# Odd layer of a two-block transformer: normalisation of scores ahead of weight splits, compression weight tiles between projection jobs, last three projection jobs one tile a step

### What does this kernel compute?

```python
h = _rmsnorm(x, norm_g[layer])
proj = jnp.einsum('bsd,de->bse', h, o_w_in[i])
(q_c, kc_, vc_, ks_, vs_, kw_, vw_, g_c, z_c, q_d, k_d, v_d, z_d) = _split(proj, ODD_SIZES)
qc = _rmsnorm(_split_heads(q_c, N_HEADS), c_qnorm_g[i])
gates = jax.nn.sigmoid(g_c).reshape(bsz, slen, 3, N_HEADS)
o_c = _nsa_attention(...)      # compressed, selected and window attention, mixed by the gates
y_c = _merge_heads(o_c) * jax.nn.silu(z_c)
o_d = _banded_attention(qd, kd, vd, slopes, SWA_WINDOW, d_sinks[i])
y_d = _merge_heads(o_d) * jax.nn.silu(z_d)
y = jnp.concatenate([y_c, y_d], axis=-1)
x = x + jnp.einsum('bse,ed->bsd', y, w_out[layer])

def _compress(x, pos, w1, b1, w2, b2):           # keys and values of the compressed attention
    blocks = x[:, :, idx] + pos                  # 15 overlapping blocks of 32 tokens
    hid = jax.nn.silu(flat(blocks) @ w1 + b1)    # w1: 2048 x 256, four weight tiles each for k and v
    return hid @ w2 + b2
```

### What does the change do?

Three things move, and no arithmetic is added or left out. (1) In the odd layer's attention VectorE normalises the scores of pair s-1 before the hook of step s and no longer after it. (2) The four tiles of the key compression come into the stream one at a time between the tiles of jobs 2 to 5, and TensorE uses each after the job ahead of it; ScalarE's copy of their sum and the fold follow two jobs later. (3) Jobs 11, 12 and 13 are cut into their two tiles, which run in steps 5 and 6, 8 and 9, 10 and 11 (before: both tiles in steps 5, 7 and 9). The PSUM banks of four jobs and the jobs that each waits for are set anew, the places of the out projection's rows are turned, and the split of the first two rows moves to later steps.

```diff
--- before.py
+++ after.py
@@ -196,8 +196,9 @@
     w1 = lambda a: list(a.reshape(4, 4, P, 256).transpose(0, 2, 1, 3).reshape(4, P, D))
     wk, wv = w1(x["c_k_w1"][0]), w1(x["c_v_w1"][0])
     qd = tiles_of(paired(s(9), 1), 0, 4)
-    u = [twice(s(1), 0), twice(s(1), 1), twice(s(2), 0), twice(s(2), 1)]
-    u += qd[:2] + wk + qd[2:] + [one(s(10)), one(s(4)), one(s(6)), one(s(11)), one(gates)] + wv
+    u = [twice(s(1), 0), twice(s(1), 1), twice(s(2), 0), twice(s(2), 1), wk[0]]
+    u += qd[:2] + [wk[1]] + qd[2:] + [wk[2], one(s(10)), wk[3]]
+    u += [one(s(4)), one(s(6)), one(s(11)), one(gates)] + wv
     u += [one(s(3)), one(s(5))] + tiles_of(paired(s(0), 1), 0, 4)
     u += tiles_of(paired(s(8), 1), 0, 4) + tiles_of(paired(s(12), 1), 0, 4)
     wo = x["w_out"][1]
@@ -300,14 +301,16 @@
     if kind == "even":
         return [F(i) for i in range(0, 16, 2)] + [K(16, 0), K(16, 1)] + [F(i) for i in range(20, 28, 2)]
     if kind == "odd":
-        return [F(0), F(2), F(4), F(10), F(12, 1), K(13, 0), K(13, 1)] + [F(i) for i in range(21, 35, 2)]
+        return [F(0), F(2), F(5), F(8), F(11, 1), K(13, 0), K(13, 1)] + [F(i) for i in range(21, 35, 2)]
     return [F(i) for i in range(0, 18, 2)] + [K(18, 0), K(18, 1), F(22), F(24)]
 
 
 WOUT = {"even": (28, EVEN_OUT), "odd": (35, EVEN_OUT), "mix": (26, EVEN_OUT)}
 Y_GROUPS = {"even": [(4, 5), (5, 6), (6, 7), (7, 8), (0, 2), (2, 4)], "odd": [(4, 6), (6, 8), (0, 1), (1, 2), (2, 3), (3, 4)],
             "mix": [(4, 6), (6, 8), (0, 2), (2, 4)]}
-ODD_BANKS = [0, 1, 2, 3, 0, 1, 2, 3, 3, 3, 3, 2, 2, 3]
+ODD_BANKS = [0, 1, 2, 3, 0, 1, 2, 1, 3, 3, 3, 2, 3, 2]
+ODD_WAITS = {4: 1, 5: 2, 6: 3, 7: 6, 8: 4, 9: 9, 10: 10, 11: 7, 12: 11, 13: 12}
+COMPRESSION_TILES = ((4, 7, 10, 12), (17, 18, 19, 20))
 HEADNORMS = {"even": [(4, 512), (5, 512), (6, 512), (7, 512)],
              "odd": [(2, 512), (3, 512), (4, 256), (7, 512), (8, 512), (9, 512)]}
 
@@ -326,7 +329,7 @@
     return tiles, last, ready
 
 
-SPLIT_HOLD = {"odd": {2: 8, 4: 13, 5: 15, 6: 15}}
+SPLIT_HOLD = {"odd": {2: 9, 4: 13, 5: 15, 6: 15}}
 SPLIT = {kind: split_plan(kind) for kind in ("even", "odd", "mix")}
 PHASES = []
 _tr = _jb = _ff = _hn = 0
@@ -458,9 +461,9 @@
         YH = rounded[:, OUT_AT:OUT_AT + KT * T].rearrange("p (k t) -> p k t", k=KT)
         ROW_AT = (OUT_AT + 2 * D, OUT_AT + 4 * D, 4 * D)
 
-        def row_of(part, i):
-
-            o = ROW_AT[i % len(ROW_AT)] + part * D
+        def row_of(kind, part, i):
+
+            o = ROW_AT[(i + (2 if kind == "odd" else 0)) % len(ROW_AT)] + part * D
             return rounded[:, o:o + D]
 
         HTt = arena[:, SPLIT_END:SPLIT_END + KT * T].rearrange("p (k t) -> p k t", k=KT)
@@ -748,14 +751,16 @@
                     ins = pe.matmul(out, w[a], x[b], start=(start and i == 0), stop=(stop and i == 2))
                 return ins
 
-            def job(kind, tile0, jb0, n):
+            def job(kind, tile0, jb0, n, only=None):
 
                 first, tiles, tt = jobs_of(kind)[n]
                 b = job_bank(kind, n)
                 phase = [p[2] for p in PHASES].index(tile0)
                 q = SPLIT[kind][0].index(first)
-                if kind == "odd" and n >= 7:
-                    pe.wait_ge(sem("job_out"), jb0 + n)
+                if only == 1:
+                    pass
+                elif kind == "odd" and n in ODD_WAITS:
+                    pe.wait_ge(sem("job_out"), jb0 + ODD_WAITS[n])
                 elif n >= 4:
                     pe.wait_ge(sem("job_out"), jb0 + n - 3)
 
@@ -764,9 +769,9 @@
                     pe.wait_ge(sem("tile_lo"), tiles_before(phase) + q + i)
 
                 if n:
-                    is_split(tiles)
+                    is_split(tiles if only is None else only + 1)
                 if tt is None:
-                    for i in range(tiles):
+                    for i in range(tiles) if only is None else (only,):
                         if n == 0:
                             is_split(i + 1)
                         u = (q + i) % RING
@@ -785,7 +790,8 @@
                             ins = three_passes(PS[:, b, i * P:(i + r) * P], (Hh[:, k, cols], Hl[:, k, cols]),
                                                (Wh[:, u:u + r, k, :], Wl[:, u:u + r, k, :]), k == 0, k == KT - 1)
                         i += r
-                ins.then_inc(sem("job_made"), 1)
+                if only != 0:
+                    ins.then_inc(sem("job_made"), 1)
 
             def headnorm(kind, hn0, i, bank):
 
@@ -860,7 +866,7 @@
                     for t in range(NTT):
                         y = [a[:, k, t * P:(t + 1) * P] for a in (YH, YL)]
                         for half in range(2):
-                            w = [row_of(part, i)[:, half * 512:(half + 1) * 512] for part in range(2)]
+                            w = [row_of(kind, part, i)[:, half * 512:(half + 1) * 512] for part in range(2)]
                             ins = three_passes(PS[:, 2 * t + half, :], y, w, i == 0, i == 7)
                             if i == 7:
                                 ins.then_inc(sem("acc_made"), 1)
@@ -911,15 +917,15 @@
 
             def odd_layer(tile0, jb0, hn0, n):
                 base = tile0
-                J = lambda i: job("odd", tile0, jb0, i)
-
-                def compress(kv):
+                J = lambda i, only=None: job("odd", tile0, jb0, i, only)
+
+                def compress(kv, parts=range(4)):
 
                     pe.wait_ge(sem("r_made"), kv + 1)
                     if kv:
                         pe.wait_ge(sem("quarters_copied"), 1)
-                    for i in range(4):
-                        tile = base + (6, 17)[kv] + i
+                    for i in parts:
+                        tile = base + COMPRESSION_TILES[kv][i]
                         tile_ready(tile)
                         w = unit(tile).rearrange("p a b -> p (a b)")
                         for quarter in range(4):
@@ -945,12 +951,15 @@
 
                 J(0)
                 J(1)
+                compress(0, (0,))
                 J(2)
-                compress(0)
+                compress(0, (1,))
                 J(3)
+                compress(0, (2,))
                 J(4)
+                compress(0, (3,))
+                J(5)
                 folded(0)
-                J(5)
                 J(6)
                 headnorm("odd", hn0, 0, 5)
                 headnorm("odd", hn0, 1, 7)
@@ -1022,14 +1031,16 @@
                         compressed_scores()
                     elif s == 5:
                         pe.wait_ge(sem("sc_passed"), 1)
-                        J(11)
+                        J(11, 0)
                     elif s == 6:
                         compressed_turned()
-                    elif s == 7:
-                        J(12)
-                    elif s == 9:
-                        pe.wait_ge(sem("pct_copied"), 1)
-                        J(13)
+                        J(11, 1)
+                    elif s in (8, 9):
+                        if s == 8:
+                            pe.wait_ge(sem("pct_copied"), 1)
+                        J(12, s - 8)
+                    elif s in (10, 11):
+                        J(13, s - 10)
 
                 pe.wait_ge(sem("qk_made"), 4 + 3)
                 pe.wait_ge(sem("quarters_copied"), 2)
@@ -1433,7 +1444,7 @@
                 act.wait_ge(*loaded(tile))
                 if i >= 3:
                     act.wait_ge(sem("row_used"), 5 * outs_before(n)[0] + i - 2)
-                act.activation(row_of(0, i), slot_of(tile), ACT.Copy).then_inc(sem("row_hi"), 1)
+                act.activation(row_of(kind, 0, i), slot_of(tile), ACT.Copy).then_inc(sem("row_hi"), 1)
 
             def y_hi(n, g):
                 lo, hi = Y_GROUPS[PHASES[n][0]][g]
@@ -1554,20 +1565,23 @@
 
                 both_halves(0)
                 both_halves(1)
+                def values_and_gates(n):
+                    ps = job_made(jb0, n)
+                    act.activation(V[:, n - 5, 0:SPAN], ps[:, 0:SPAN], ACT.Copy)
+                    act.activation(gates[:, n - 5, :], ps[:, SPAN:SPAN + 24], ACT.Copy).then_inc(sem("job_out"), 1)
+
                 square_and_copy(jb0, hn0, 2, 0, flat(Q2[:, 0:2, :]))
-                quarters_copied(0)
                 square_and_copy(jb0, hn0, 3, 1, flat(Q2[:, 2:4, :]))
                 square_and_copy(jb0, hn0, 4, 2, KD, T)
+                quarters_copied(0)
                 act.preload_act_table(ACT.Silu)
+                values_and_gates(5)
                 act.wait_ge(sem("hid_made"), 1)
                 for ht in range(2):
                     ins = act.activation(hidk[:, ht, :], PS[:, 6, 32 * ht:32 * ht + 2 * NCMP], ACT.Silu,
                                          bias=par("k_b1", ht, 1))
                 ins.then_inc(sem("hid_out"), 1)
-                for n in range(5, 7):
-                    ps = job_made(jb0, n)
-                    act.activation(V[:, n - 5, 0:SPAN], ps[:, 0:SPAN], ACT.Copy)
```

(44 more changed lines are left out.)

### What did one profiled run look like?

One profiled execution on the slowest core, in us unless ns is written; L12 is line 12 of the kernel. 1 busy time (PEld: TensorE's weight loads), 2 busy tenths in 40 slices (PEclk: granted clock), 3 DMA queues, 4 the chain that ended last, 5 costly groups with the idle time before them and its releaser, 6 DMA issues.

```text
span 1487.4 us, 27462 instructions
## 1 busy us (share of the span) xinstructions
PE 1411.8 (95%) x10610; PEld 1212.6 (82%) x10610; DVE 957.8 (64%) x1439; ACT 790.3 (53%) x1272; POOL 9.9 (1%) x23
## 2 busy tenths in 40 slices
PE   6998998889999999999999999999999999999998
PEld 6986786767888889978788887888879988688886
DVE  4977637766666576756766666666576846766565
ACT  5455556555555565523655556555565532655554
POOL 1000000000000000000000000000000000000000
PEclk9999998989999999989999999999999999999999
DMA  8632463125655554301455564655545401366551
GB/s 326 236 117 64 154 234 115 58 71 185 199 181 188 193 175 152 114 3 59 170 189 197 179 192 167 208 181 190 191 151 188 143 2 34 126 212 196 184 188 66
DMA packets 62639, 229.73 MB, mean 154 GB/s; under 512 B 6992, under 2 KB 6992, under 8 KB 62304
## 3 DMA queue, kind: packets, MB, share of 16 engines
q1 hardware_dynamic: 60624, 219.71, 44.1%
q0 software_dynamic: 1936, 8.89, 1.8%
HBM read 227.53 MB, written 1.05 MB: 154 GB/s over the span
## 4 chain that ended last, share of the span: by engine, by line
PE 84%; DVE 8%; ACT 6%; issue 1%; DMA 1%; DVEq 0%; SPq 0%; ACTq 0%; PEldq 0%
PE PS L1054 22%; PE PS L748 22%; PE PS L1068 16%; PE PS L1056 11%; DVE w_lo L1872 1%; ACT arena L1402 1%; PE PS L1223 1%; PE PS L1255 1%; PE PS L1261 1%; DVE out_operands L1894 1%; DVE x_res L1909 1%; PE PS L736 1%; PE PS L1205 1%; PE PS L848 1%; ACT arena L1488 1%
## 5 line engine op out<-in xcount | busy, mean ns | idle before, releaser
L1054 PE MATMUL PS<-hT_both,w_hi 128*128 128x512 f32 x1408 | 502.7, 399 | 2.9 <-DVE hT_both L1861 2.9
L1056 PE MATMUL PS<-hT_both,w_lo 128*128 128x256 f32 x1408 | 396.0, 281 | 0.0
L1054 PEld LDWEIGHTS PS<-hT_both,w_hi 128*128 128x128 f32 x1408 | 265.6, 189 | 69.0 <-issue 4.1
L748 PE MATMUL PS<-hT_both,w_hi 128*128 128x256 f32 x1456 | 269.2, 287 | 6.6 <-DVE hT_both L1861 3.0
L1056 PEld LDWEIGHTS PS<-hT_both,w_lo 128*128 128x128 f32 x1408 | 266.9, 190 | 3.1
L748 PEld LDWEIGHTS PS<-hT_both,w_hi 128*128 128x128 f32 x1456 | 229.8, 194 | 11.2 <-issue 8.5
L748 PE MATMUL PS<-hT_both,w_lo 128*128 128x256 f32 x728 | 207.4, 285 | 0.0
L2153 DVE TENSOR_TENSOR w_lo<-weight_ring,w_hi 128x1024 fp32r<-128x1024 f32 x176 | 207.2, 1220 | 0.0
L2159 DVE TENSOR_TENSOR w_lo<-weight_ring,w_hi 128x1024 fp32r<-128x1024 f32 x88 | 107.9, 1226 | 124.0 <-ACT w_hi L1645 124.0
L1636 ACT ACTIVATE w_hi<-weight_ring 128x1024 fp32r<-128x1024 f32 x176 | 175.4, 1045 | 0.0
L1872 DVE TENSOR_TENSOR w_lo<-weight_ring,w_hi 128x1024 fp32r<-128x1024 f32 x107 | 126.1, 1220 | 52.9 <-ACT w_hi L1426 52.6
(11 more groups left out here) (289 smaller groups left out, 1790.8 us busy)
## 6 DMA issues: line engine op xcount, KB each, us to landing
weight_ring<-in_stream SPq DMA_DIRECT2D x411, 512.0 KB, 4.4
norm_gain<-in_gains_in POOLq DMA_DIRECT2D x9, 512.0 KB, 4.1
consts<-in_csts POOLq DMA_DIRECT2D x1, 1864.0 KB, 9.8
arena<-in_taps_in SPq DMA_DIRECT2D x4, 384.0 KB, 3.8
arena<-in_bias_in POOLq DMA_DIRECT2D x1, 1152.0 KB, 12.4
x_res<-in_x_in SPq DMA_DIRECT2D x2, 512.0 KB, 4.1
lora<-in_lora_in POOLq DMA_DIRECT2D x2, 512.0 KB, 3.8
x_out<-yT SPq DMA_DIRECT2D x2, 512.0 KB, 2.6
```

The costliest lines, as they stand in the source:

```text
L748: ins = pe.matmul(out, w[a], x[b], start=(start and i == 0), stop=(stop and i == 2))
L1054: pe.matmul(PS[:, b, :], Wh[:, u, k, :], HT2[:, k], start=(k == 0), stop=(k == KT - 1), skip_group_check=True)
L1056: ins = pe.matmul(PS[:, b, 0:T], Wl[:, u, k, :], Hh[:, k, :], start=False, stop=(k == KT - 1), skip_group_check=True)
```

### What were the times without the change?

| | before |
|---|---|
| median of 3 runs | 1493.2 us (1490.09 to 1500.03) |
| profiled execution, its time | 1489.16 us |
| profiled execution, span | 1487.4 us |
| TensorE matmul busy | 1411.8 us, 95% |
| VectorE busy | 957.8 us, 64% |
| ScalarE busy | 790.3 us, 53% |
| mean granted TensorE clock | 0.977 |
| mean DMA rate | 154 GB/s |

### Faster or slower?

The edit hardly moved the run time (-0.49%).

The change gained half a per cent: 1486.87 us (1484.25 to 1488.29, 7 runs) against 1493.2 us (1490.09 to 1500.79, 7 runs), a ratio of 0.9951 with a 95% interval of 0.993 to 0.9972.

What follows compares the result with a forecast made beforehand. TensorE, busy for 95% of the span, was taken to bound the kernel; 4.5 + 2.5 + 1.5 - 0.5 = 8 us off 1493.2 us gave 1485 us, with a range of 1478 to 1493 us at 8 in 10.

Steps and rivals of the forecast that it cites:

- The normalisation ahead of the hook: In the odd layer's attention, TensorE's 8.7 us of waits for normalised scores should fall to about 4: gain about 4.5 us.
- The drain: Behind the last pair, up to the half-clock start of the out projection: stays, as the last pairs' chain is unchanged.
- The compression in pieces: Key compression tiles spread out: the 2.0 us wait for a weight split mostly goes; about 2.5 us gain together with the banks.
- The new banks: New PSUM bank order takes most of TensorE's 2.0 us wait for a bank; about 2.5 us gain together with the compression.
- Single tiles in steps 10 and 11: From 297 to 315 us TensorE is idle 3.6 of 18 us; job tiles there fill about half: 1.5 us gain.
- row 1's split: Split of an out projection row, now in the drain: takes back about 0.5 us.

### Why the total was right and its parts were not

The main cause of the gain is VectorE's order: in each step of the attention (one pair of heads) the scores are normalised ahead of VectorE's other work, the weight splits, the compressed softmax and the out projection's row splits. With that edit alone in the kernel before, the odd layer took 150.5 us up to its out projection instead of 155.4 us, and with it alone taken out of the changed kernel the layer took 155.5 us instead of 152.0 us; the whole program took 0.9957 (0.9934 to 0.9979) of before's time with the order alone and 0.9993 (0.9974 to 1.0011) with the other parts alone. Of the other two parts neither gained: each cost some 0.8 us beside the new order, in single traces. The forecast of 1485 us lay 1.9 us from the measured 1486.87 us, but its sum of 8 us was twice the 4.0 us by which the two profiled spans differ, and several of its terms were wrong. (A job is a projection of one to four weight tiles into one bank of PSUM; jobs 8 to 13 run inside the attention.)

- **The normalisation ahead of the hook (VectorE's other work of the step), forecast at 4.5 us from shorter waits for normalised scores.** Right as the mechanism and near in size, the size partly by luck: 4.9 us alone, of which 2.9 us by the end of step 6 and 2.0 us in the drain, where nothing was forecast; 3.5 us beside the other parts. Where the time comes from was partly missed. Of the 8.7 us of waits, the longest, 3.2 us in step 1, gave nothing: after the change TensorE waits 3.2 us for ScalarE's copy of job 9, a few instructions on. The 1.3 us of step 4 didn't show either: at job 11's start, right behind it, the kernels were level (103.7 and 103.6 us). The gain up to step 6 came with the wait of 2.9 us in step 5, where the normalisation had stood behind 2.9 us of VectorE's waiting for ScalarE, two splits of 2.4 us together and the compressed softmax, and where VectorE so had time to spare. The forecast had judged that by one window around step 1, in which VectorE was busy for 7.91 of 12 us. The Trainium skill says in the page "Perfetto Trace Analysis", section "Optimization Strategy", to find the gaps of the limiting engine, name what releases each, and make those dependencies start sooner. The trace agrees for the gap of 2.9 us and shows the limit of it for that of 3.2 us, which only changed its releaser.
- **The drain (the steps in which the pairs run out), forecast to stay as it was.** This step failed. Between step 10's end and the out projection the kernel before took 13.4 us and with the order changed 11.3 us; with the order changed in steps 11 to 14 alone, 11.4 us. VectorE's other work in the drain includes the splits of the out projection's first two rows; one of them, 1.13 us, stood on before's chain of waits ahead of a normalisation, and it was counted as fixed. It accounts for 1.0 us, up to the transposes of step 11. The other 1.0 us falls where before ran its matmuls at a granted clock of 0.51 (6.8 us busy) and the kernel with the order changed in steps 11 to 14 at 0.95 (3.9 us busy), and whether the order caused that is open. In the program the order in the drain was worth 0.9975 (0.996 to 0.999). In the changed kernel the drain takes 13.0 us, with a job tile of 3.1 us in it, and taking the new order out of it changed nothing there.
- **The compression in pieces, forecast with the new banks at 2.5 us of gain.** This step failed in sign. The wait ahead of job 5 went from 2.0 to 2.6 us, and with the compression back in a block the layer was 0.8 us shorter. The window had shown a full DMA, 401 GB/s, and the forecast took that for the limit. But a compression tile's slot in the ring is free only when TensorE has used the tile, and the loads are issued in order. In pieces, the third slot comes free at 25.4 us of the layer, job 5's last tile is loaded into it, and ScalarE waited 1.9 us for that load before it could split the tile. In the kernel before ScalarE had waited 0.2 us for the load of the tile ahead of it and not at all for that of the last one, to which it came behind two passes over job 3's sums. With the third tile used one job sooner, job 5 started at 29.7 and not at 31.6 us.
- **The new banks.** The wait ahead of job 8 fell by 1.3 us, as forecast, and came back whole as a wait of 1.4 us ahead of job 9, for ScalarE's copy of job 8. A second wait behind the first, on the same engine, had not been looked for.
- **Single tiles in steps 10 and 11, forecast at 1.5 us of gain less 0.5 us for row 1's split.** This term failed as well: with jobs 11 to 13 whole the layer was 0.8 us shorter. The forecast counted what the tiles fill and not what they leave. They did fill: TensorE was idle for 15.1 us of the layer and not 17.8 us, and its waits for copied scores fell from 4.4 to 3.2 us. But step 7 was left without a job, TensorE waited 1.9 us there for VectorE, and at the start of step 12's transposes the kernels were level (145.6 and 145.8 us). Behind it, row 1's split on ScalarE, 0.95 us and not 0.5 us, stands ahead of the last copy of transposed scores, for which TensorE then waited 2.3 us and not 1.4 us. Its busy time was also 3.6 us longer, at a granted clock of 0.93 and not 0.97; what that adds to the 0.8 us is open.

Along this path the terms add up: 4.9 us for the order, less 0.8 us for the pieces, less 0.8 us for the single tiles, are 3.3 us, against 3.4 us measured. Along the other they don't split so: with the old order the pieces and the single tiles together cost 0.1 us, and the order then gains 3.5 us. That the total came out is in part luck. Inside the layer 3.4 us were gained where 8 were forecast, and the medians differ by 2 us more than the traces; where those 2 us come from is open. The two costs of 0.8 us are at the edge of what a single trace tells, as the same code was 0.7 us apart in two of them. That of the pieces is borne out by seven traces at the fold of the value sums (48.7 to 49.6 us in a block, 50.2 to 50.5 us in pieces), and that of the single tiles by the 0.95 us on ScalarE's chain.

### What carries over to other kernels?

In a software pipeline, each engine should first do what the limiting engine waits for in this step and then the work that is due later; of all parts here that one gained, and it only moves one call. A wait that is taken away is worth only what the next wait behind it leaves: look for the next releaser before counting it. Work that is moved to fill idle time leaves a hole where it was: look at what the engine will wait for there. In a ring of buffers that is refilled in order, spreading work out also spreads the release of its slots, so look which later load each release stands ahead of, and count small splits in a drain one by one. Before a cost or a gain is read from two single traces, compare the clock that each was granted in the stretch.

### What did the runs show of the hardware?

A stretch in which TensorE is idler isn't always one at a lower clock. At the end of the attention the same matmuls had 5.0 us of idle time at a granted clock of 0.75 before (303 to 321 us) and 6.3 us at 0.96 with VectorE's order changed alone (300 to 316 us). The half-speed stretches, at 1.2 GHz, also fall into other steps from kernel to kernel: six transposes took 0.88 us or, at a granted clock of 0.50, 1.54 us, and where matmuls run slowly a wait behind them shrinks. In the kernel with the order changed in the drain alone, job 11 took 7.4 instead of 6.0 us (granted clock 0.78 and 1.00), and the wait in step 5 was 1.0 us where it had been 2.9 us in the same code. A single wait is thus worth less than its length, and two single traces were 0.7 us apart at the same place without any cause in the code.

The switch of ScalarE's function table on the chain took 1.28 us and the Silu began at its end, at 311.43 us. In after:

```profile
310.14 1.28 ACT L1630 ACT_TABLE_LOAD   x1
```

The page "ScalarE: Activation LUTs" of the Trainium skill, section "What ACT_TABLE_LOAD costs", states 1283 ns for the load, with which the trace agrees, and about 1380 ns more for a drain, of which nothing is seen between the load and the Silu here.
